# Routing of a mixture-of-experts layer: token list and gate list in two products instead of one

## The diff under test

`owner` holds the token alone (50 columns), and `place` and `owner` are of type fp32r, so that each of the 16 products of `lists` is one pass. The gates get a table of their own, `gate_owner` in plain float32, written by one operation after the list of tokens, and a product of their own, `slot_gates`, of 16 float32 products with `place` read as float32. It stands on TensorE between `lists` and `gates`. The arithmetic of the gates (sum, reciprocal, product) moves from ahead of the tables to behind them. GpSimd waits for the list of tokens before the rows' requests, and for the list of gates before it fills `lst`.

```diff
--- before.py
+++ after.py
@@ -268,8 +268,9 @@
 
         early = ExitStack()
         early.enter_context(nc.sbuf_tensor("halves_in_use", [P, RAW + 4, HALF], F32))
-        place = early.enter_context(nc.sbuf_tensor("place_in_block", [P, ST * TOP, P], F32))
-        owner = early.enter_context(nc.sbuf_tensor("owner", [P, ST * TOP, 2, LISTS], F32))
+        place = early.enter_context(nc.sbuf_tensor("place_in_block", [P, ST * TOP, P], F32R))
+        owner = early.enter_context(nc.sbuf_tensor("owner", [P, ST * TOP, LISTS], F32R))
+        gate_owner = early.enter_context(nc.sbuf_tensor("gate_owner", [P, ST * TOP, LISTS], F32))
         in_block = early.enter_context(nc.sbuf_tensor("in_block", [P, ST * TOP, LISTS], F32))
         empty = early.enter_context(nc.sbuf_tensor("empty", [P, LISTS], F32))
         gate_of = early.enter_context(nc.sbuf_tensor("gates_by_token", [P, ST, 3, E_N], F32))
@@ -430,7 +431,7 @@
         bv_order += [f"cx{i}" for i in range(4)]
         BV = Groups(nc, ctx, "bv", [0, 1, 2, 3], bv_order)
         BA = Groups(nc, ctx, "ba", [4, 5, 6, 7], ba_order)
-        CV = Groups(nc, ctx, "cv", [0, 1, 2], [f"w{i}" for i in range(DK)] + ["pos", "be", "lists", "gates"])
+        CV = Groups(nc, ctx, "cv", [0, 1, 2], [f"w{i}" for i in range(DK)] + ["pos", "be", "lists", "slot_gates", "gates"])
         CA = Groups(nc, ctx, "ca", [3, 6, 7], [f"t{i}" for i in range(8)])
         DV = Groups(nc, ctx, "dv", [0, 1, 2, 3, 6, 7], [f"t{i}" for i in range(8)])
 
@@ -793,8 +794,15 @@
             for n in range(ST * TOP):
                 if n % TOP == 0:
                     pe.wait_ge(onehot_ready, n // TOP + 1)
-                m = mm(ps[:, CV.bank(g), 0:2 * LISTS], place[:, n, :], owner[:, n].rearrange("p c b -> p (c b)"),
-                       n == 0, n == ST * TOP - 1)
+                m = mm(ps[:, CV.bank(g), 0:LISTS], place[:, n, :], owner[:, n], n == 0, n == ST * TOP - 1)
+            m.then_inc(CV.full, 1)
+
+            g = "slot_gates"
+            pe.wait_ge(CV.free, CV.reusable(0, g))
+            pe.wait_ge(onehot_ready, ST + 1)
+            for n in range(ST * TOP):
+                m = mm(ps[:, CV.bank(g), 0:LISTS], place[:, n, :].bitcast(F32), gate_owner[:, n], n == 0,
+                       n == ST * TOP - 1)
             m.then_inc(CV.full, 1)
 
             g = "gates"
@@ -1148,15 +1156,10 @@
             nc.vector.tensor_copy(be_r[:], be_bc[0:1, :]).then_inc(be_ready, 1)
             dve.sem_inc(low, 2)
             nc.vector.reduce_sum(slotf, hot2, AX.X)
-            dve.wait_ge(gate_exp, 1)
-            nc.vector.reduce_sum(gsum, gates, AX.X)
             dve.drain()
             nc.vector.tensor_scalar(base, slotf, -(P - 1) / 2, 1.0 / P, ALU.add, ALU.mult)
-            nc.vector.reciprocal(gsum, gsum)
             dve.drain()
             nc.vector.tensor_scalar(base, base, WHOLE, -WHOLE, ALU.add, ALU.add)
-            nc.vector.tensor_tensor(value[:, :, 1].rearrange("p (t k) -> p t k", k=TOP), gates,
-                                    gsum.unsqueeze(2).to_broadcast([P, ST, TOP]), ALU.mult)
             dve.drain()
             nc.vector.scalar_tensor_tensor(rem, base, -float(P), slotf, ALU.mult, ALU.add)
             nc.vector.tensor_tensor(in_block[:], cst[:, 0:LISTS].unsqueeze(1).to_broadcast([P, ST * TOP, LISTS]),
@@ -1164,24 +1167,36 @@
             dve.drain()
             for t in range(ST):
                 n0, n1 = t * TOP, (t + 1) * TOP
-                nc.vector.tensor_tensor(owner[:, n0:n1], in_block[:, n0:n1, :].unsqueeze(2).to_broadcast([P, TOP, 2, LISTS]),
-                                        value[:, n0:n1, :].unsqueeze(3).to_broadcast([P, TOP, 2, LISTS]), ALU.mult)
+                nc.vector.tensor_tensor(owner[:, n0:n1], in_block[:, n0:n1, :],
+                                        value[:, n0:n1, 0:1].to_broadcast([P, TOP, LISTS]), ALU.mult)
                 nc.vector.tensor_tensor(place[:, n0:n1, :], cst[:, 0:P].unsqueeze(1).to_broadcast([P, TOP, P]),
                                         rem[:, n0:n1].unsqueeze(2).to_broadcast([P, TOP, P]), ALU.is_equal)
                 dve.drain().then_inc(onehot_ready, 1)
 
+
+            dve.wait_ge(gate_exp, 1)
+            nc.vector.reduce_sum(gsum, gates, AX.X)
+            dve.drain()
+            nc.vector.reciprocal(gsum, gsum)
+            dve.drain()
+            x = full(CV, "lists")[:, 0:LISTS]
+            nc.vector.tensor_scalar(empty[:], x, 0.0, None, ALU.is_equal)
+            nc.vector.tensor_tensor(value[:, :, 1].rearrange("p (t k) -> p t k", k=TOP), gates,
+                                    gsum.unsqueeze(2).to_broadcast([P, ST, TOP]), ALU.mult)
+            dve.drain()
+            nc.vector.scalar_tensor_tensor(list_tok[:], empty[:], q_(par2, "dump"), x, ALU.mult, ALU.add)
+            dve.drain().then_inc(list_ready, 1)
+            dve.sem_inc(CV.free, 1)
+
+            nc.vector.tensor_tensor(gate_owner[:], in_block[:], value[:, :, 1:2].to_broadcast([P, ST * TOP, LISTS]), ALU.mult)
+            dve.drain().then_inc(onehot_ready, 1)
             nc.vector.tensor_tensor(hot2, hot, value[:, :, 1:2].to_broadcast([P, ST * TOP, E_N]), ALU.mult)
             dve.drain()
             nc.vector.reduce_sum(gate_of[:, :, 0, :], hot2.rearrange("p (t k) e -> p t e k", k=TOP), AX.X)
             dve.drain()
             nc.vector.tensor_copy(gate_of[:, :, 1:3, :], gate_of[:, :, 0:1, :].to_broadcast([P, ST, 2, E_N]))
             dve.drain().then_inc(route_ready, 1)
-
-            x = full(CV, "lists")[:, 0:2 * LISTS].rearrange("p (c b) -> p c b", c=2)
-            nc.vector.tensor_scalar(empty[:], x[:, 0, :], 0.0, None, ALU.is_equal)
-            dve.drain()
-            nc.vector.scalar_tensor_tensor(list_tok[:], empty[:], q_(par2, "dump"), x[:, 0, :], ALU.mult, ALU.add)
-            nc.vector.tensor_copy(list_gate[:], x[:, 1, :])
+            nc.vector.tensor_copy(list_gate[:], full(CV, "slot_gates")[:, 0:LISTS])
             dve.drain().then_inc(list_ready, 1)
             dve.sem_inc(CV.free, 1)
             dve.wait_ge(gates_high, 1)
@@ -1557,6 +1572,7 @@
 
             rows_of(list_tok[:, 0:1], 0)
             rows_of(list_tok[:, 1:2], 1)
+            pool.wait_ge(list_ready, 2)
             take_list(BLOCKS, 1)
             take_list(0, 0)
             def block_rows(b, s, last=False):
```

## The program it belongs to

```python
logits = jnp.dot(h, w_router, preferred_element_type=jnp.float32) + b_router
top_logit, top_idx = lax.top_k(logits, TOP_K)
gate = jax.nn.softmax(top_logit, axis=-1)
...
slot = pad_start[e_sorted] + jnp.arange(n_pair) - start[e_sorted]
slot_tok = jnp.full((n_slots,), n_tok).at[slot].set(flat_tok[order])
slot_gate = jnp.zeros((n_slots,)).at[slot].set(flat_gate[order])
...
def expert_block(args):
    tok, g, e = args
    xb = h_pad[tok]
    gu = xb @ w_gate_up[e] + b_gate_up[e]
    y = clamped_swiglu(gu) @ w_down[e] + b_down[e]
    return y * g[:, None]
...
out = jnp.zeros((n_tok + 1, d)).at[slot_tok].add(y.reshape(n_slots, d))
```

## Where the time went without the edit

| | |
|---|---|
| median of 3 runs | 2404.06 us (2403.72 to 2404.42) |
| time of the profiled execution | 2404.06 us |
| span of its trace | 2402.2 us |
| TensorE busy, share of span | 2357.3 us, 98% |
| VectorE busy | 1974.5 us, 82% |
| ScalarE busy | 1350.3 us, 56% |
| GpSimd busy | 727.2 us, 30% |
| mean granted TensorE clock | 0.991 |
| share of the chain that ended last | PE 89%, DVE 6%, DVEq 2%, ACT 1% |

### Profiler output for the unedited kernel

One profiled execution on the slowest core, in us unless ns is written; L12 is line 12 of the kernel. 1 busy time (PEld: TensorE's weight loads), 2 busy tenths in 40 slices (PEclk: granted clock), 3 DMA queues, 4 the chain that ended last, 5 costly groups with the idle time before them and its releaser, 6 DMA issues.

```text
span 2402.2 us, 31491 instructions
## 1 busy us (share of the span) xinstructions
PE 2357.3 (98%) x10797; PEld 1913.0 (80%) x10797; DVE 1974.5 (82%) x1791; ACT 1350.3 (56%) x1273; POOL 727.2 (30%) x406
## 2 busy tenths in 40 slices
PE   8999999999999999999979999999999999999998
PEld 7777788786877877887868888888888888888887
DVE  7887598686875988886279999999999999999995
ACT  5442233434423235425367777877878777777773
POOL 5333262333433523342322222222222221222200
PEclk9999999999999999999989999999999999999998
DMA  6232156222412682320279999999999999999993
GB/s 239 96 123 80 62 161 217 78 79 70 148 63 63 219 305 72 114 90 25 91 242 393 380 380 370 382 379 374 379 376 376 380 366 389 370 377 382 372 372 121
DMA packets 107836, 573.98 MB, mean 239 GB/s; under 512 B 17049, under 2 KB 17209, under 8 KB 57914
## 3 DMA queue, kind: packets, MB, share of 16 engines
q1 hardware_dynamic: 89466, 512.42, 56.9%
q0 software_dynamic: 18000, 60.35, 8.9%
q10 hardware_dynamic: 288, 0.14, 0.0%
HBM read 560.25 MB, written 25.71 MB: 244 GB/s over the span
## 4 chain that ended last, share of the span: by engine, by line
PE 89%; DVE 6%; DVEq 2%; ACT 1%; issue 1%; POOL 0%; ACTq 0%; DMA 0%; POOLq 0%
PE ps L1731 87%; PE ps L1302 2%; DVE scr L2596 2%; DVEq L2600 1%; PE ps L700 0%; DVE mix L2585 0%; DVE mix L2488 0%; POOL pieces_split L2793 0%; DVE scr L2486 0%; DVE scr L2354 0%; DVE w_split L1466 0%; DVE scr L2571 0%; DVE scr L1011 0%; ACT scr L2121 0%; DVE hT L1686 0%
## 5 line engine op out<-in xcount | busy, mean ns | idle before, releaser
L1466 DVE TENSOR_TENSOR w_split<-raw,w_split 128x2048 fp32r<-128x2048 f32 x384 | 873.9, 2290 | 93.6 <-ACT w_split L1394 83.0
L1731 PE MATMUL ps<-y_split,pieces_split 128*128 128x512 f32 x3600 | 842.4, 394 | 11.2 <-POOLq L2805 7.5
L1394 ACT ACTIVATE w_split<-raw 128x2048 fp32r<-128x2048 f32 x384 | 735.3, 1915 | 161.8 <-PE ps L1731 158.4
L1731 PEld LDWEIGHTS ps<-y_split,pieces_split 128*128 128x128 f32 x3600 | 677.1, 189 | 162.4 <-issue 21.0
L1731 PE MATMUL ps<-w_split,rows_T 128*128 128x512 f32 x3072 | 729.9, 392 | 1.0 <-DVE rows_T L1472 1.0
L1731 PEld LDWEIGHTS ps<-w_split,rows_T 128*128 128x128 f32 x3072 | 576.2, 188 | 119.7 <-DVE rows_T L1472 1.5
L2793 POOL TENSOR_TENSOR pieces_split<-pieces,pieces_split 128x1024 fp32r<-128x1024 f32 x151 | 374.2, 2489 | 606.6 <-ACT pieces_split L2065 476.4
L2065 ACT ACTIVATE pieces_split<-pieces 128x1024 fp32r<-128x1024 f32 x144 | 151.3, 1058 | 398.5 <-PE ps L1731 368.2
L1731 PE MATMUL ps<-w_split,hidden_T 128*128 128x512 f32 x1536 | 358.8, 390 | 1.4 <-DVE hidden_T L1472 1.4
L1731 PEld LDWEIGHTS ps<-w_split,hidden_T 128*128 128x128 f32 x1536 | 288.4, 188 | 61.3 <-DVE hidden_T L1472 1.7
L1554 POOL DMA_INDIRECT acc_rows<-rows,lst x32 | 63.5, 1985 | 316.9 <-ACT rows L1413 316.9
(11 more groups left out here) (301 smaller groups left out, 2020.9 us busy)
## 6 DMA issues: line engine op xcount, KB each, us to landing
raw<-in_w_moe SPq DMA_DIRECT2D x384, 1024.0 KB, 7.2
pieces<-in_pieces SPq DMA_DIRECT2D x181, 512.0 KB, 3.6
scr<-in_ada POOLq DMA_DIRECT2D x48, 512.0 KB, 5.6
scr<-in_ple SPq DMA_DIRECT2D x2, 1536.0 KB, 6.5
acc_rows<-in_zeros POOLq DMA_DIRECT2D x5, 512.0 KB, 10.6
h_rows<-shift_row SPq DMA_DIRECT2D x1, 2052.0 KB
hT<-in_xT SPq DMA_DIRECT2D x8, 256.0 KB, 5.8
h_rows<-scr POOLq DMA_DIRECT2D x4, 512.0 KB, 10.2
```

The lines of the kernel that those rows point to most:

```text
L1394: nc.scalar.activation(wsp[:, (p - earlier) % SPLIT, 0], raw[:, p % RAW if raw_at is None else raw_at, :], ACT.Copy).then_inc(high, 3 if p ...
L1466: nc.vector.tensor_tensor(wsp[:, at_, 1], raw[:, p % RAW if raw_at is None else raw_at, :], wsp[:, at_, 0].bitcast(F32), ALU.subtract).the ...
L1731: return pe.matmul(out, lhsT, rhs, start=start, stop=stop)
```

## On the chip

Run time stayed within half a per cent, up by 0.23%.

| | before | after |
|---|---|---|
| median of 10 runs | 2404.2 us (2403.11 to 2407.05) | 2410.34 us (2408.77 to 2410.56) |
| ratio | | 1.0023, 95% interval 1.0015 to 1.0032 |
| time of the profiled execution | 2404.06 us | 2409.16 us |
| span of its trace | 2402.2 us | 2407.3 us |
| mean granted TensorE clock | 0.991 | 0.990 |

The change made the kernel slower: 6.1 us between the medians, 0.23% by the ratio. Its interval, 0.15% to 0.32%, lies clear of zero but on both sides of 0.2%. First the timeline of the changed kernel around the routing (start us, length us, engine, line, operation, shapes, count, and in brackets the idle time before it); its lines answer to the earlier trace rows, and L1170 to the old L1167.

The account below looks back on a forecast made before the run. The prediction took the start of TensorE's experts' loop, held by the gates' product, as the bound; the gates' list's 32 added passes would end that product 3.0 to 5.4 us later, taken as 5 us: 2409.0 us, range 2406.2 to 2410.8.

Parts of the forecast that it names:

- The place of the bound: Start of the experts' loop on TensorE, at 1230.25: reached through the gates' product ending at 1221.17, not through the gathered rows.
- The gain in the tables: Owner table halved, about 0.2 us less in each of four groups, gate arithmetic moved, perhaps 0.25 us: tables end near 1217.0.
- The sum: End of the gates' product: table ready near 1219.6, 32 passes of 4.1 to 6.5 us, then 0.45 us: 3.0 to 5.4 us later.
- The forecast of slower by over 0.2%: Whole kernel's time: chance 0.52 of slower by over 0.2%, against 0.43 within 0.2% and 0.05 faster.
- The way to the other side: Strongest way to not slower: quick passes in the gates' list and quicker first expert products; leaves 1.3 us, 2405.4 us.
- the fast pace: Gates' list on TensorE: 0.13 us a pass, as while the clock was high, 4.1 us for 32 passes.
- The other half of that way: First 24 expert products: the busier TensorE keeps its clock for them, 5.6 us like the later 24 instead of 7.31.
- The slow pace: Gates' list on TensorE: 0.204 us a pass, 6.5 us for 32, chosen because TensorE has been little busy before; 5 us taken.

## Review

### Why the prediction was right: what held, and what was mis-sized

**The place of the bound held.** The prediction said that the loop of experts is led by TensorE and that its start hangs on the small product of the gates by token, not on the gathered rows. The rows were requested 2.8 us sooner (12.46 instead of 15.23 us behind the scan of the block counts), and TensorE's wait of 5.7 us for them went away, yet the first expert product came 6.78 us later. With all 16 products of the gates' list kept, the gates' product put ahead of them and VectorE's copy of their result put off, the distance from the scan to the first expert product fell from 29.82 to 25.88 us; the median fell by 1.0 us only.

**The main cause** is the separate product of the gates' list: 16 float32 products, 32 passes, that TensorE makes in program order ahead of the gates' product, on which ScalarE's and VectorE's next steps wait. In the changed kernel they took 7.04 us. With 15 of the 16 left out, the distance fell by 4.40 of the 6.78 us. The other way round, making the product once more in the kernel before, and changing nothing else, made that kernel 4.2 us slower in the median and its distance 3.60 us longer. The remaining 2.4 us are mainly VectorE's order: sum, reciprocal, the tokens' list and the new table of 800 elements (0.99 us) stand ahead of the gates by token, which come 2.1 us later. With one product, that order put back and the gates' product ahead of the gates' list, the distance was 23.06 us, the kernel before's 23.04, and the time 2403.35 us.

The split into 4.4 and 2.4 us holds for the profiled executions. By the medians the 15 products are worth 2.7 us. The executions of that kernel lie between 2405.0 and 2409.6 us, and the trace is of one of the short ones; why the others took longer stays open.

**The gain in the tables held.** Forecast: tables ready 9.8 us behind the scan (1217.0 in the old trace); measured 9.65 (1215.59 in the new), against 10.69 before. The list of tokens was read at 10.8 us, where 10.5 was forecast. Its single passes run in groups of four, each group waiting for its table; the last four ended 1.1 us behind the last table, where 0.7 was allowed. They start 0.21 us apart, as the float32 passes do at a clock of 0.50, and there are half as many of them.

**The sum was right in its terms and low in its total.** I forecast up to 5.4 us and took 5; the trace has 6.78, the medians 6.1. Three terms were small: the gates' list began 12.83 us behind the scan, not 12.4 (0.4 us, it waits for the tokens' list to be read); it took 7.04 us, not 6.5 (0.5 us); and the gates' product behind it took 0.87 us, not 0.45 (0.4 us). The last two are one fault: I took the old list's mean pace, in which the clock had already risen for the last 5 of 32 passes, and the old gates' product, made with the clock up. In the new one the clock was at 0.50 to the end. All three misses go the same way. The median of 2410.34 us lies in the range of 2406.2 to 2410.8, near its top. The forecast of slower by over 0.2% came true by little: 0.23%, with an interval from 0.15% to 0.32%.

**The way to the other side was real, but the kernel didn't take it.** I named the fast pace of the passes as what could save the time. In the kernel before, with the product simply made once more right behind the old list, its 32 passes took 3.59 us, less than the 4.1 us that I had given the fast pace. In the changed kernel they took 7.04 us at a granted clock of 0.50. With wider products and 512-column filler around them the clock was at 1.00, they took 3.79 us, and the kernel 2406.63 us. The changed kernel thus pays about 3.7 of its 6.8 us for the low clock in the two products. The other half of that way failed even there: the clock was back at 0.50 before the experts' loop began, and its first 24 products took 7.62 us, not 5.6. The slow pace was the right choice, but my ground for it, that TensorE has been little busy before, holds only in part: with its idle time filled by 128-column products the passes still took 7.07 us, and the time was 2410.39 us. Filled with 512-column products, it did lift the clock.

The Trainium skill, page "TensorE: Matmul & The Clock Gate", section "What's actually happening", says that the clock has two levels, half when the array is idle and full after sustained busy time. Both levels are in these traces, 0.50 and 1.00. By that rule alone, the 128-column filler should have lifted it; the trace of the kernel with that filler shows 0.50 through 14 us of products with hardly a gap, and the measurement decides.

### What to carry to other kernels

Ask what stands behind a new product in its engine's program order, not only what the product feeds: the gates' list was needed late, but it stood ahead of something needed at once. A price per pass read from a row holds only at that row's granted clock, so read the clock of the stretch beside it and ask whether the changed work still raises it. Splitting one product in two, to have half of it early, saves no pass of the other half: the 100-column product took 32 passes, and so did the 50-column one, beside the 16 single passes of the early half.

### What the runs showed of the hardware

- A pass with its own load of 128x128 weights cost the same for 50, 100 and 128 columns: at a granted clock of 0.50 the passes start 0.21 us apart in the old list (100 columns), in the gates' list (50) and in the 128-column filler; at 1.00 they start 0.11 us apart (the product made once more, 50 columns, 32 passes in 3.59 us; the wide one, 100 columns, 32 passes in 3.79 us). At 512 columns it does count: 0.43 us at 1.00 and 0.85 us at 0.50.
- An fp32r product of 50 columns is one pass, also 0.21 us behind the last at a clock of 0.50, where a float32 product is two. So it costs half. The whole list still took 4.23 us for 16 passes, because each group of four waited for its table.
- The clock didn't rise during 14 us of 50- and 128-column products. It did near the end of the old list of 100 columns, and during 512-column filler. What sets them apart I didn't isolate.
